# A two-block transformer kernel: order of VectorE and ScalarE work around the two down products, and the place of two DRAM accumulations

### Which function is being tuned?

```python
# first block, end
h2 = _rmsnorm(x, norm2_w) * (1.0 + scale2) + shift2
ffn = jnp.dot(jax.nn.silu(jnp.dot(h2, w_ffn_gate)) * jnp.dot(h2, w_ffn_up), w_ffn_down)
x = x + gate2 * ffn
x = _rmsnorm(x, final_norm_w)
# second block
z = rms_norm(h, attn_norm[l]) @ w_in[l]
...
u = causal_dwconv(rms_norm(h, ffn_norm[l]) @ w_up[l], conv_w[l], conv_b[l])
gate, up = jnp.split(u, 2, axis=-1)
h = h + (jax.nn.silu(gate) * up) @ w_down[l]
```

### What was edited?

Seven edits. (1) The limit of one weight split per step in the first four steps, and two later, holds for both down products and not for `dn` alone. (2) In `2dn`, the split of left group 4 moves from step 5 to step 3, and the six left sums of products 6 and 5 move from steps 2 to 10 to steps 6 to 11. (3) The last pair of `2up` has its second gate, its second convolution and its first product at other steps. (4) In `dn`, the residual of the lower rows' right half (`lower_rows`) moves from the last steps to steps 31 and 33, and the copy of product 6 from step 32 to step 30. (5) The last tile's left half becomes `last_rows`, which for the second tile comes three steps after step 47. (6) The steps of the norms after `dn` move. (7) On GpSimd's queue, two accumulations into `up_sums_dram` are issued behind the four copies that they follow, ahead of the norm statistics and not behind them.

```diff
@@ schedule
-                if name == "dn" and len(hi_at[k]) > (what[0] > 3):
+                if name in SEVEN and len(hi_at[k]) > (what[0] > 3):
                     break
@@ program
-        SPLITS = {..., "2dn": {0: 2, 1: 3, 5: 4, 6: 5, 7: 6, 8: 7, ...}}
+        SPLITS = {..., "2dn": {0: 2, 1: 3, 3: 4, 6: 5, 7: 6, 8: 7, ...}}
-        SUMS_AT = {2: ("6", 0), 4: ("6", 1), 6: ("6", 2), 8: ("5", 0), 9: ("5", 1), 10: ("5", 2), 12: ("3", 0), 14: ("3", 1), 16: ("3", 2)}
+        LAST_SUMS = {12: ("3", 0), 14: ("3", 1), 16: ("3", 2)}
+        SUMS_AT = {"dn": {2: ("6", 0), 4: ("6", 1), 6: ("6", 2), 8: ("5", 0), 9: ("5", 1), 10: ("5", 2), **LAST_SUMS},
+                   "2dn": {6: ("6", 0), 7: ("6", 1), 8: ("6", 2), 9: ("5", 0), 10: ("5", 1), 11: ("5", 2), **LAST_SUMS}}
@@ scalar_program, after_dn
                 if t > 1:
-                    w.after(4 - t, root)
+                    w.after(2, root)
...
-                w.after((7, 8, 10, 10)[t], lambda: norm_gain("n3", t, dense.of(("dn", "3", 1))))
+                w.after((8, 9, 10, 10)[t], lambda: norm_gain("n3", t, dense.of(("dn", "3", 1))))
@@ scalar_program, steps of dn
-                if s == 32:
+                if s == 30:
                     take("6", "u", SGR[0:2], lambda r: dve.of(("dn", "c11", r)))
@@ scalar_program, last pair of 2up
-                        w.after(5, lambda: gate(10, 1))
+                        w.after(6, lambda: gate(10, 1))
@@ vector_program, after_dn
-                w.after((3, 4, 3, 4)[t], last_norm)
-                w.after((6, 6, 5, 7)[t], lambda: norm_scale("n3", t))
-                w.after((7, 9, 10, 10)[t], lambda: norm_gain("n3", t))
-                w.after((8, 10, 11, 11)[t], lambda: norm_low("n3", t))
+                w.after((3, 4, 4, 4)[t], last_norm)
+                w.after((6, 8, 6, 7)[t], lambda: norm_scale("n3", t))
+                w.after((9, 10, 10, 10)[t], lambda: norm_gain("n3", t))
+                w.after((9, 12, 11, 11)[t], lambda: norm_low("n3", t))
@@ vector_program, steps of dn
+            def last_rows(r):
+                added(SGR[r], SGR[r], "4", r, "c21 4")
+                gated(SGR[r], 0, 2 + r, ("dn", "x", 2 + r))
...
-                if s == 46:
-                    lower_rows(1)
+                if s in (31, 33):
+                    lower_rows((s - 31) // 2)
...
                             after_dn(0)
-                            w.after(6, lambda: lower_rows(0))
                             after_dn(1)
                     if s == (42, 47)[r]:
-                        added(SGR[r], SGR[r], "4", r, "c21 4")
-                        gated(SGR[r], 0, 2 + r, ("dn", "x", 2 + r))
+                        if r:
+                            w.after(3, lambda: last_rows(1))
+                        else:
+                            last_rows(0)
                         after_dn(2 + r)
@@ vector_program, last pair of 2up
-                        w.after(4 if last else 3, lambda j=j: conv(j, 0, 1))
-                        w.after(5 if last else 4, lambda j=j: product(j, 0))
+                        w.after(5 if last else 3, lambda j=j: conv(j, 0, 1))
+                        w.after(4, lambda j=j: product(j, 0))
@@ pool_program
+            on.wait_ge(s_up_copy, 64)
+            e.dma_start(up_sums_dram[0], whole["B11"], accum_op=ADD, max_dma_last_dim=2048).then_inc(s_up_sums, 16)
+            e.dma_start(up_sums_dram[2], whole["B22"], accum_op=ADD, max_dma_last_dim=2048).then_inc(s_up_sums, 16)
             for t in range(T):
                 for hp in (0, 1):
                     on.wait_ge(*dve.of(("stats", t, hp)))
...
-            on.wait_ge(s_up_copy, 64)
-            e.dma_start(up_sums_dram[0], whole["B11"], accum_op=ADD, max_dma_last_dim=2048).then_inc(s_up_sums, 16)
-            e.dma_start(up_sums_dram[2], whole["B22"], accum_op=ADD, max_dma_last_dim=2048).then_inc(s_up_sums, 16)
```

More of the change, by code:

```diff
@@ L717, in program @@
         SPLIT_AT = {**{2 * n - 7: n for n in range(4, 15)}, 25: 15, 27: 16, 29: 17, 31: 19, 32: 18, 33: 20}
-        SPLITS = {"dn": {0: 2, 2: 3, **SPLIT_AT}, "2dn": {0: 2, 1: 3, 5: 4, 6: 5, 7: 6, 8: 7, **{s: n for s, n in SPLIT_AT.items() if n > 7}}}
+        SPLITS = {"dn": {0: 2, 2: 3, **SPLIT_AT}, "2dn": {0: 2, 1: 3, 3: 4, 6: 5, 7: 6, 8: 7, **{s: n for s, n in SPLIT_AT.items() if n > 7}}}
         LEFT_IN = [*range(5)] * 3 + [1, 2, 3, 5, 0, 6]
-        SUMS_AT = {2: ("6", 0), 4: ("6", 1), 6: ("6", 2), 8: ("5", 0), 9: ("5", 1), 10: ("5", 2), 12: ("3", 0), 14: ("3", 1), 16: ("3", 2)}
+        LAST_SUMS = {12: ("3", 0), 14: ("3", 1), 16: ("3", 2)}
+        SUMS_AT = {"dn": {2: ("6", 0), 4: ("6", 1), 6: ("6", 2), 8: ("5", 0), 9: ("5", 1), 10: ("5", 2), **LAST_SUMS},
+                   "2dn": {6: ("6", 0), 7: ("6", 1), 8: ("6", 2), 9: ("5", 0), 10: ("5", 1), 11: ("5", 2), **LAST_SUMS}}
         ACT2 = A(0, 11264).rearrange("p (j m s) -> p j m s", j=11, m=2)
@@ L2688, in left_work @@
                     left_low(key, SPLITS[key][s])
-                if s in SUMS_AT:
-                    left_sum(key, *SUMS_AT[s])
+                if s in SUMS_AT[key]:
+                    left_sum(key, *SUMS_AT[key][s])
             def up_left_sum(key, z):
```

### What did one profiled run look like?

One profiled execution on the slowest core, in us unless ns is written; L12 is line 12 of the kernel. 1 busy time (PEld: TensorE's weight loads), 2 busy tenths in 40 slices (PEclk: granted clock), 3 DMA queues, 4 the chain that ended last, 5 costly groups with the idle time before them and its releaser, 6 DMA issues.

```text
span 1513.6 us, 24439 instructions
## 1 busy us (share of the span) xinstructions
PE 1475.0 (97%) x9967; PEld 1270.3 (84%) x9967; DVE 1167.9 (77%) x1913; ACT 765.3 (51%) x1236; POOL 78.3 (5%) x101
## 2 busy tenths in 40 slices
PE   7999999999999999999999989999999999999899
PEld 5777888778877899999988867777788999999687
DVE  6679887765487688888789776787566878888986
ACT  4453334553232265445466553766625566666653
POOL 1000001000000011000000012210011000000000
PEclk9999999999999999999999999999999999999999
DMA  9788127977787767977356517869713456555474
GB/s 386 266 305 312 56 70 208 260 214 268 247 296 289 261 247 251 254 182 175 104 162 207 181 32 241 183 128 193 158 57 96 129 153 188 185 185 169 158 223 139
DMA packets 106840, 295.88 MB, mean 195 GB/s; under 512 B 12644, under 2 KB 12772, under 8 KB 105576
## 3 DMA queue, kind: packets, MB, share of 16 engines
q1 hardware_dynamic: 72632, 220.60, 42.9%
q0 software_dynamic: 34096, 73.71, 21.5%
HBM read 280.61 MB, written 87.29 MB: 243 GB/s over the span
## 4 chain that ended last, share of the span: by engine, by line
PE 77%; DVE 13%; DMA 4%; ACT 3%; issue 2%; POOL 0%; SPq 0%; DVEq 0%; ACTq 0%
PE bank L846 74%; PE bank L858 4%; DVE wl L2173 3%; DVE AR L2207 3%; DMA raw<-in_wst 2%; DVE AR L2214 2%; DVE Hl L2207 1%; ACT wh L1559 1%; DMA CST<-in_down 1%; DVE ACC L2170 1%; DVE AR L2517 1%; DVE CST L2207 1%; DVE X L2207 0%; DVE AR L2210 0%; DVE G L2214 0%
## 5 line engine op out<-in xcount | busy, mean ns | idle before, releaser
L1559 ACT ACTIVATE wh<-raw 128x1024 fp32r<-128x1024 f32 (+1 forms) x294 | 308.1, 1049 | 358.9 <-PE bank L846 284.2
L2173 DVE TENSOR_TENSOR wl<-raw,wh 128x1024 fp32r<-128x1024 f32 (+1 forms) x294 | 353.9, 1209 | 75.8 <-ACT wh L1559 75.7
L846 PE MATMUL bank<-wh,Hh 128*128 128x512 f32 (+1 forms) x732 | 298.3, 408 | 12.7 <-DVE wl L2173 8.3
L846 PE MATMUL bank<-Hh,wh 128*128 128x256 f32 (+2 forms) x968 | 297.2, 307 | 6.2 <-ACT CST L2090 2.9
L846 PE MATMUL bank<-Hl,wh 128*128 128x256 f32 (+2 forms) x968 | 295.2, 305 | 0.0
L846 PE MATMUL bank<-Hh,wl 128*128 128x256 f32 (+2 forms) x968 | 295.2, 305 | 0.0
L846 PE MATMUL bank<-wh,Hl 128*128 128x512 f32 (+1 forms) x732 | 285.3, 390 | 0.0
L846 PE MATMUL bank<-wl,Hh 128*128 128x512 f32 (+1 forms) x732 | 284.6, 389 | 0.0
L846 PEld LDWEIGHTS bank<-Hh,wh 128*128 128x128 f32 (+1 forms) x968 | 184.5, 191 | 16.1 <-DVE wl L2173 5.0
L846 PEld LDWEIGHTS bank<-Hl,wh 128*128 128x128 f32 (+1 forms) x968 | 184.6, 191 | 8.5 <-issue 0.5
L846 PEld LDWEIGHTS bank<-Hh,wl 128*128 128x128 f32 (+1 forms) x968 | 184.6, 191 | 8.4
(11 more groups left out here) (305 smaller groups left out, 2358.7 us busy)
## 6 DMA issues: line engine op xcount, KB each, us to landing
raw<-in_wst SPq DMA_DIRECT2D x202, 512.0 KB, 5.1
sums_dram<-in_down POOLq DMA_DIRECT2D x11, 2816.0 KB, 32.9
up_sums_dram<-in_wst POOLq DMA_DIRECT2D x6, 5120.0 KB, 42.4
raw<-up_sums_dram SPq DMA_DIRECT2D x40, 512.0 KB, 3.3
raw<-sums_dram SPq DMA_DIRECT2D x37, 512.0 KB, 4.0
raw<-in_down SPq DMA_DIRECT2D x25, 512.0 KB, 3.7
CST<-in_down SPq DMA_DIRECT2D x11, 1024.0 KB, 5.8
sums_dram<-CST SPq DMA_DIRECT2D x11, 1024.0 KB, 4.6
```

The source lines that it names most:

```text
L846: return e.matmul(o, l, r, start=start, stop=stop, skip_group_check=True)
L1559: e.activation(HI[slot[i]][:, 0:width(i)], raw_of(i), ACT.Copy).then_inc(*w_hi.mark(i))
L2173: e.tensor_tensor(LO[slot[i]][:, 0:n], raw_of(i), HI[slot[i]][:, 0:n].bitcast(f32), SUB).then_inc(*w_lo.mark(i))
```

### How long did it take before?

| what | value |
|---|---|
| median of 3 runs | 1517.27 us (1516.71 to 1517.64) |
| the profiled execution: its own time, its span | 1515.5 us, 1513.6 us |
| TensorE matmul, busy | 1475.0 us, 97% of the span |
| TensorE weight load, busy (overlaps matmul) | 1270.3 us, 84% |
| VectorE, busy | 1167.9 us, 77% |
| ScalarE, busy | 765.3 us, 51% |
| GpSimd, busy | 78.3 us, 5% |
| mean granted TensorE clock | 0.994 |

### What was predicted before the run?

TensorE was taken to bound the kernel, with idle time at two hand-overs where split weights come late. Gains of 3.5 + 1 + 2 = 6.5 us, taken as 5.5 us, gave 1511.8 us, range 1507.5 to 1516.0.

### Faster or slower?

Run time went down by 0.52%.

The changed kernel takes 1507.51 us (median of 5 runs, 1507.09 to 1510.95), the kernel before, run beside it, 1516.71 us (1513.13 to 1517.64). The ratio is 0.9948 with a 95% interval of 0.9934 to 0.9962: by it the kernel takes 7.9 us less, between 5.8 and 10.0 (the two medians differ by 9.2). The profiled execution took 1507.51 us, its span is 1505.7 us, which is 7.9 us less than the 1513.6 us of the kernel before.

The account below looks back on a forecast made before the run.

Parts of the forecast that it names:

- first hand-over: 862 to 900 us, end of the first down product to the next projection: 3.5 us of idle and 1 us of clock gained.
- the accumulations: Accumulations in DRAM leave a stretch with DMA share 0.96 for one with 0.40: 0 us gained.
- TensorE loses 2.39 us in the first, little of it to weights: Stretch with DMA share 0.96, which the accumulations leave: TensorE's loss there is hardly due to weights, so 0 us gained.
- 4.3 us less ahead of the splits: End of the first down product: the lower rows' six additions, 0.72 us apart, leave VectorE's queue for the product's middle.
- that half: 862 to 900 us: 3.5 us of 6.85 us idle counted, as the last tile's norm must still be ready.
- 1 us of its clock: 862 to 900 us, granted clock 0.91: 2.8 us on offer for the clock, 1 us counted as gain.
- sitting on the last rows: First hand-over: ScalarE no longer sits 4.94 us on the last rows with the next weight split behind it.
- The danger: First hand-over: the last tile's norm must be ready some ten short steps later, and TensorE gets there sooner; half counted.
- Second hand-over: 1386 to 1425 us, second up product's last pair to second down product: 2 us of 4.67 us idle gained.
- The left sums put later: Second hand-over: with one split per step, lets conversions run ahead of splits that wait 2.06 us; 2 us together.
- The rival: TensorE waits for last tile's norm and second down product's weights, 3 us more than before: 1520 us; chance of slower 0.08.

### Why was the prediction right, and where it was wrong?

The change made the kernel 7.9 us faster (ratio 0.9948; 1507.51 us against 1516.71). Two parts of it did that. Moving the two accumulations in DRAM out of the attention stretch gave 3.9 us: with that edit alone on the kernel before, the stretch from 47 to 294 us took 243.61 us in place of 247.53, and the kernel 2.4 to 6.2 us less (1510.2 us against 1515.48 for the kernel before beside it). The limit of one weight split per step at the start of the second down product gave about 3 us: with it alone the last stretch took 259.63 us, 262.2 to 263.2 in the kernels without it and without the new tables of the left sums, and the kernel 1.1 to 3.9 us less (1513.3 us against 1515.58). The edits at the end of the first down product gave nothing: alone, 1515.05 us against 1515.48.

The time and the direction were forecast well: 1511.8 us, 1507.5 to 1516.0, with a chance of 0.70 for faster. But the measured time lies at the very edge of that range, and no part of the sum had the right size: 4.5 + 2 + 0 us were predicted, 6.5 in all and taken as 5.5, for the first hand-over, the second and the accumulations, and about 0 + 3 + 3.9 us were measured. That errors of either sign nearly met in the total is luck.

**Accumulations, predicted 0, measured 3.9 us.** The prediction put this term at nothing, since TensorE loses little to weights in the attention stretch: the step that failed is "TensorE loses 2.39 us in the first, little of it to weights". TensorE's waits there are for attention tensors, at 1.20 and 0.82 us, and were taken as such. One step further back, ScalarE waited 4.12 us for a weight load, with the copy of an attention bank behind it in its queue, and VectorE 2.90 us for the copy. The granted clock, 0.76 for 7 us behind the waits, added 1.7 us by an estimate, 7 us x (1 - 0.76). The load was late because of the transfers: a load of 512 KB took 9.0 us at the median beside the accumulations and 4.3 us without them, and when copies of 10 MB were put there in the changed kernel, 8.9 us, and the kernel fell back to 1515.76 us.

The Trainium skill, "DMA: Bandwidth & Descriptors", section "Issuing engines are not separate DMA queues", says that transfers started by different engines run on the same 16 DMA engines and interleave; this case's trace agrees, with 9.0 against 4.3 us for loads that SyncE issues beside transfers that GpSimd issues.

**First hand-over, predicted 4.5 us, measured 0.** The prediction moved 4.3 us of additions for the lower rows away from the end of the product and counted half of TensorE's idle time there, and 1 us of its clock, as gain. The steps that failed are "4.3 us less ahead of the splits" and, behind it, that half. The lower rows' additions did leave VectorE's queue there, and no wait for split weights is left between 862 and 905 us (6.6 us of them before). But in the middle of the product, where they went, VectorE had only about 2 us to spare: three idle times of 0.36, 0.29 and 1.33 us between 853 and 862 us, which the changed kernel doesn't have. The upper rows, which start the norms, came at 860.01 us; the kernel before had them at 862.87 with TensorE 4.96 us later, so they came 2.1 us later against TensorE. TensorE then waited 1.81 us for the first scaled tile. And the third tile's gain stood on ScalarE behind the fourth tile's second norm, which itself waited 2.31 us for VectorE: TensorE waited 4.36 us. With the gain put one step earlier this wait was 2.12 us and the stretch took 201.51 us in place of 205.83. Nor did ScalarE stop sitting on the last rows, as the prediction had it: it waited 4.27 us for them in place of 4.94. The clock gave nothing back, 0.91 from 862 to 900 us in both kernels. With the lower rows put back the stretch took 205.66 us: the move neither gained nor cost. The danger was named in the prediction, that a norm must still be ready when TensorE gets there sooner, but for the last tile, and only half was charged for it; it took all.

**Second hand-over, predicted 2 us, measured about 3 (3.8 between the two traces).** The mechanism was right, that splits done too far ahead hold up the convolutions; the term was mis-sized. TensorE's two waits of 3.28 and 1.39 us went down to one of 1.00 us, and the granted clock, 0.72 in the 10 us behind the long wait, became 1.00. The prediction took the idle time there for late split weights; the longer wait was for the low part of a left factor, made late by the last pair's convolutions. With the limit alone these started 5.1 us sooner on VectorE, which before sat idle 2.73 us behind a weight split that waited on ScalarE for its transfer, and then did two weight splits, 2.3 us, ahead of them. Of these 3.7 us and, by an estimate, 10 us x (1 - 0.72) = 2.8 us a part came back as later short waits, 1.4 us in all between 1425 and 1505 us; the rest of the difference wasn't traced. The left sums put later, which the prediction had named beside the limit, add nothing that is resolved once the limit is there (259.72 us without them, 259.2 to 260.3 with them).

**The rival** (last rows put off make TensorE wait for the last tile's norm, and fewer splits ahead starve the second down product: 1520 us) came by half. The wait for the norms came, 4.36 us for the third tile's, held up by the fourth's, and with the 1.81 us for the first tile's it took the place of the 6.6 us for split weights. The weights were not starved: TensorE waited 1.0 us from 1386 to 1425 us in place of 4.7.

### What carries over to other kernels?

Follow a TensorE wait back over every queue to the first thing that came late: a load can hold up ScalarE, ScalarE a copy, the copy VectorE, and only the last of them is named. Bulk transfers that nobody needs yet belong where the loads have slack, here a stretch with a DMA share of 0.40 in place of one with 0.96. And work moved out of a crowded hand-over must go where its engine is idle, and what then comes first in each queue must be what the bound engine needs first.

### What did the runs show of the hardware?

A wait of TensorE can cost more than its length. Behind the 1.20 and 0.82 us of idle time in attention the granted clock was 0.76 for 7 us, at the first hand-over 0.79 from 889 to 905 us, the wait of 4.36 us included, and behind 3.28 us at the second 0.72 for 10 us: each a mean between full speed (2.4 GHz) and half of it (1.2 GHz). Behind the 3.28 us, 128x512 matmuls started 0.43 us apart at the low level and 0.23 us apart at the full one. Behind the wait of 2.12 us, in the run with the third tile's gain put first, it stayed at 1.00. The loss can so be nearly twice the wait, and a wait cut in half can give back more than its half: 2.2 us less of that wait came with 3.2 to 4.3 us less of time.

Whether the low clock is paid for depends on what TensorE waits for next. At the first hand-over of the kernel before, a wait of 2.41 us was followed by the low level (0.50 from 880.98 to 883.90 us); with the accumulations moved alone, a wait of 2.40 us at the same matmul was followed by full speed (1.00 from 876.88 to 879.80 us). The next wait, for a split weight, made up for it:

```profile
885.38 0.50 PE L846 MATMUL bank<-wh,Hh 128*128 128x512 f32 x1 [1.47 <-DVE wl L2173]
```

```profile
881.27 0.50 PE L846 MATMUL bank<-wh,Hh 128*128 128x512 f32 x1 [2.72 <-DVE wl L2173]
```

In both, this matmul starts 106.08 us behind the mark in the first down product, and the stretch takes 204.90 and 204.77 us. There the split on VectorE set the pace, and the slower clock only filled the wait.

Copies held up the weight loads as much as accumulations of the same size did, 8.9 against 9.0 us at the median for a load of 512 KB, and cost TensorE more: 250.30 us for the attention stretch against 247.53.
